# Odd layers of a hybrid diffusion step: one norm step per group, and both first w1 tiles for each block in turn

## The edit

`oproj` takes a list of how many norm pieces follow each of its eight groups, 1, 1, 1, 1, 2, 2, 2, 2 by default; the odd layers pass one each (for block 2, none behind the first group). Four pieces of block 0's norm are put into `s1` of block 2 and one behind each `s2` group of block 2. In `ffn_first` the order of the first w1 groups becomes tile 0 block 0, tile 1 block 0, tile 0 block 1, tile 1 block 1, and `w1_four` gets two norm pieces between its halves and one behind each of its four groups. `need` now drives only the oldest norm.

```diff
     def need(li, b):
         while (li, b) in unfinished:
-            drive(background)
+            if next(background[0], "end") == "end":
+                background.pop(0)
...
-    def oproj(l, b):
+    def oproj(l, b, norm=(1, 1, 1, 1, 2, 2, 2, 2)):
...
-            drive(background, 1 if dc < 4 else 2)
+            drive(background, norm[dc])
...
     def s1(l, *ts):
         for g0 in range(0, 4, 2):
             for t in ts:
                 o.step("s1", l, t, g0, o.bank("s1.y", l, t, g0))
-                drive(background, 1 if t > 3 and t < 8 and g0 else 0)
+                yield g0
...
-        s1(l, 4, 5, 6, 7)
+        for g0 in s1(l, 4, 5, 6, 7):
+            drive(background, g0 // 2)
...
-        both(s2(1), oproj(l, 0))
-        s1(l, 8, 9, 10, 11)
-        second = s2(2)
-        both(second, oproj(l, 1), second)
-        both(oproj(l, 2))
+        one = (1,) * 8
+        def paced(gen, n):
+            for i, got in enumerate(gen):
+                drive(background, n[i])
+                yield got
+        both(s2(1), oproj(l, 0, one))
+        for i, _ in enumerate(s1(l, 8, 9, 10, 11)):
+            drive(background, int(i in (2, 4, 5, 7)))
+        second = paced(s2(2), (1,) * 9)
+        both(second, oproj(l, 1, one), second)
+        both(oproj(l, 2, (0,) + (1,) * 7))
...
     def ffn_first(l, agen):
         def groups(fq, bs):
             for b in bs:
                 if fq == 0:
-                    w1_four(l, fq, b)
+                    w1_four(l, fq, b, two_steps)
                 for fl in range(4):
                     if fq:
                         w1_group(l, fq, b, fl)
-                    drive(background)
+                        drive(background)
...
-        groups(0, (0, 1))
+        groups(0, (0,))
+        groups(1, (0,))
+        groups(0, (1,))
         next(agen, None)
-        groups(1, (0, 1))
+        groups(1, (1,))
         groups(0, (2,))
```

More of the change, by code:

```diff
@@ L636, in ffn_second @@
                 if to_odd and b == 2 and i < 2:
-                    s1(l + 1, 2 * i, 2 * i + 1)
+                    for _ in s1(l + 1, 2 * i, 2 * i + 1):
+                        pass
                 if to_odd:
```

## The program it belongs to

```python
for l in range(4):
    sh1, sc1, g1, sh2, sc2, g2 = ada_mod(cond, w_ada[l], b_ada[l])
    h = x * (1 + sc1) + sh1
    if l % 2 == 0:
        mix = concat(lru_mixer(h), sgu_mixer(h)) @ w_out_ab[l // 2]
    else:                                   # real part of a 2-D DFT, then a linear map
        mix = fourier_mixer(h) @ w_out_c[l // 2]
    x = layer_norm(ALPHA * x + g1 * mix, ln_g[l, 0], ln_b[l, 0])
    h = x * (1 + sc2) + sh2
    f = square(relu(h @ ffn_w1[l])) @ ffn_w2[l]
    x = layer_norm(ALPHA * x + g2 * f, ln_g[l, 1], ln_b[l, 1])
```

## The kernel as it stood

| | before |
|---|---|
| median of three runs | 2118.72 us |
| profiled execution, its own time | 2139.36 us |
| its span (slowest core, core 6) | 2137.8 us |
| spans of the eight cores | 2094.1 to 2137.8 us |
| PE busy | 1954.6 us, 91% |
| DVE busy | 1111.3 us, 52% |
| ACT busy | 837.2 us, 39% |
| chain that ended last | PE 70%, DVE 13%, ACT 8%, DMA 6% |
| z step, DVE L1309, mean | 738 ns |
| multiply or subtract of a norm, DVE L1301, mean | 1173 ns |
| granted TensorE clock, core 6, 1750 to 1770 us | 0.74 |
| granted TensorE clock, core 6, 736 to 760 us | 0.81 |

### Its profile

One profiled execution on the slowest core, in us unless ns is written; L12 is line 12 of the kernel. 1 busy time (PEld: TensorE's weight loads), 2 busy tenths in 40 slices (PEclk: granted clock), 3 DMA queues, 4 the chain that ended last, 5 costly groups with the idle time before them and its releaser, 6 DMA issues.

```text
span 2137.8 us, 26552 instructions; the slowest of 8 cores (2094.1 to 2137.8 us)
## 1 busy us (share of the span) xinstructions
PE 1954.6 (91%) x11082; PEld 957.1 (45%) x11280; DVE 1111.3 (52%) x1729; ACT 837.2 (39%) x1306; POOL 202.9 (9%) x258
## 2 busy tenths in 40 slices
PE   2579889999999999999988888999999998999997
PEld 1234434444444544444433443444444554444446
DVE  0786674632256465332477867655124746642235
ACT  1773573420034443320268557543001454332013
POOL 1003001000000210000011030010000031000000
PEclk9789999999988889999999999999999999999999
DMA  9872377679562035776262625838456302323212
GB/s 192 159 129 39 57 133 109 101 117 138 99 158 65 1 60 99 128 120 108 43 109 40 109 40 100 155 64 155 79 96 180 84 1 40 64 55 58 41 40 100
DMA packets 32031, 195.88 MB, mean 92 GB/s; under 512 B 3596, under 2 KB 6180, under 8 KB 11304
## 3 DMA queue, kind: packets, MB, share of 16 engines
q0 software_dynamic: 23184, 163.85, 45.3%
q1 hardware_dynamic: 8728, 30.33, 4.2%
HBM read 351.64 MB, written 6.34 MB: 167 GB/s over the span
## 4 chain that ended last, share of the span: by engine, by line
PE 70%; DVE 13%; ACT 8%; DMA 6%; issue 3%; SPq 0%; POOL 0%; ACTq 0%; DVEq 0%
PE pb L952 69%; DVE XS L1301 4%; ACT BIG L1144 4%; DVE BIG L1309 3%; DVE BIG L1433 2%; DMA XS<-xin 2%; DMA RING<-w_ada 2%; DVE BIG L1301 1%; ACT BIG L1147 1%; ACT L1144 1%; DVE XS L1309 1%; ACT HB L1144 1%; DMA RING<-w_in_ab 1%; PE pb L1108 1%; DVE BIG L1306 1%
## 5 line engine op out<-in xcount | busy, mean ns | idle before, releaser
L952 PE MATMUL pb<-BIG,RING 128*128 128x512 bf16 (+1 forms) x3869 | 865.7, 379 | 11.9 <-DVE BIG L1301 3.0
L952 PE MATMUL pb<-HB,RING 128*128 128x512 bf16 x3565 | 823.8, 388 | 24.4 <-DVE BIG L1309 3.9
L952 PEld LDWEIGHTS pb<-BIG,RING 128*128 128x128 bf16 x3968 | 385.5, 99 | 434.3 <-issue 52.6
L952 PEld LDWEIGHTS pb<-HB,RING 128*128 128x128 bf16 x3648 | 360.1, 100 | 463.7 <-issue 49.3
L1309 DVE SCALAR_TENSOR_TENSOR XS<-pb,MOD,XS 128x512 f32<-128x512 f32 (+1 forms) x196 | 143.9, 738 | 519.1 <-PE pb L952 519.0
L1309 DVE SCALAR_TENSOR_TENSOR BIG<-pb,BIG 128x512 bf16<-128x512 f32 x384 | 258.2, 688 | 289.5 <-ACT BIG L1144 289.2
L1144 ACT ACTIVATE BIG<-pb 128x512 bf16<-128x512 f32 (+1 forms) x432 | 247.9, 596 | 386.2 <-PE pb L952 372.7
L1144 ACT ACTIVATE HB<-XS 128x512 bf16<-128x512 f32 (+1 forms) x196 | 121.5, 621 | 642.9 <-DVE XS L1309 629.9
L1301 DVE TENSOR_TENSOR XS<-XS,pb 128x1024 f32<-128x1024 f32 (+1 forms) x200 | 231.2, 1173 | 16.5 <-PE pb L1108 13.7
L952 PE MATMUL pb<-BIG 128*128 128x512 bf16 (+4 forms) x460 | 116.8, 389 | 55.8 <-ACT BIG L1147 31.7
L1144 ACT ACTIVATE HB<-XS,B2T,G2T 128x512 bf16<-128x512 f32 x168 | 127.3, 806 | 85.5 <-DVE XS L1301 85.5
(11 more groups left out here) (80 smaller groups left out, 890.9 us busy)
## 6 DMA issues: line engine op xcount, KB each, us to landing
RING<-ffn_w POOLq DMA_DIRECT2D x82, 1024.0 KB, 9.0
RING<-w_ada POOLq DMA_DIRECT2D x48, 1024.0 KB, 10.4
RING<-w_in_ab POOLq DMA_DIRECT2D x15, 1024.0 KB, 10.0
RING<-w_out_ab POOLq DMA_DIRECT2D x8, 1024.0 KB, 9.7
BIG<-pd SPq DMA_DIRECT2D x4, 2048.0 KB, 17.1
BIG<-w_out_c SPq DMA_DIRECT2D x4, 2048.0 KB, 8.0
XS<-xin SPq DMA_DIRECT2D x8, 512.0 KB, 38.4
yout<-XS SPq DMA_DIRECT2D x8, 512.0 KB, 2.8
```

The source lines that it names most:

```text
L952: return q.run(e.matmul(out, lhsT=lhsT, rhs=rhs, start=start, stop=stop, **kw))
```

## Forecast, written ahead of the run

TensorE was taken to bound both odd stages, stopping only where another engine is late. Layer 3's 10.6 us plus layer 1's 4.1 less 2.4 gave 12.3 us; 13.7 was taken: 2105 us, 8 in 10 between 2097 and 2114.

## Measured

The kernel now needs 1.0% less time.

The changed kernel took 2099.05 us in the median of five runs, against 2118.72 us. In two of the five runs the four cores of one die had a mean granted clock of 0.89 to 0.94 and the time was 2177.56 and 2246.95 us, so the ratios here leave such slow runs of either kernel out. The ratio is 0.9895 with a 95% interval of 0.9855 to 0.9934, that is 22 us off and a time of 2096.5 us.

The account below looks back on a forecast made before the run.

Parts of the forecast that it names:

- the two norm steps a group: Last four groups of a projection: VectorE owes 3.1 us against TensorE's 1.9, falls behind, and the sums stop TensorE 3.1 us.
- Layer 1 of this core loses only 2.3 and 1.8 us, 4.1 together: Layer 1 of the profiled core: the waits and lower clock counted as gain there, 4.1 us together.
- a new wait: Block 0's transposes, three Fourier groups (1.4 us) behind its statistics: about 1.2 us exposed in each layer, 2.4 in all.
- some microseconds more: Cores that run layer 1 at full clock may win this beyond the 12.3 us sum; 13.7 us was taken.
- the price of the statistics: VectorE's chain between a norm's statistics and its transposes was taken to need 2.6 us.
- the 2.6 us wait: Transposes after the first block of w1 wait for VectorE's chain; with w1 groups put between, the wait goes.
- the sum had 3.3: Layer 3: 3.3 us of clock loss counted as gain, beside 7.3 us of waits.
- sixteen matmuls: Layer 3, behind the stop at the sums: they take 5.61 us at the lower clock instead of about 3.8.
- The way to a slower kernel: Beside the third block, VectorE's new load stops TensorE over 2.5 us, lower clock following in both layers; slower 0.05.
- 4.3 us of VectorE against about 4: Three norm steps a Fourier round: VectorE's work per round against the time available, part of the case for a slower kernel.
- 2124 us: Time if, besides new stops, the clock is held down elsewhere in return for a denser TensorE.

## Review

### Why the prediction was right in direction and too small

**Main cause, shown.** TensorE waits less for VectorE and ScalarE around the norms (9.1 us before and 3.1 after in layer 3, on core 2, a typical one), and the lower clock that stood behind those waits went with them (10.2 us and none). The gain comes out of one stretch of each odd layer, from block 2's first Fourier step to its first w1 groups (median of the eight cores): 99.05 to 89.1 us in layer 1 and 99.65 to 88.9 us in layer 3, 20.7 us together, against 22 us by the ratio of 0.9895. Somewhat over half of it is waits of TensorE taken away, the rest is the lower clock that came behind them. On core 2, half of 10.2 us is 5.1, and 6.0 + 5.1 = 11.1 us against 10.9 us by which core 2's 99.8 us fell to 88.9. With block 0's norm spread alone the kernel took 0.9951 of the time before, with the new w1 part alone (the new order of the first w1 groups and the norm steps between their halves) 0.995.

The sum "85.8 us + waits + half of the time at the lower clock" fits most layer 3 stretches that were compared with it, one core of each kernel. Its 85.8 us is taken from the changed kernel (88.9 us less 3.1 of waits, no lower clock); it gives 100.0 for before (measured 99.8), 93.9 with block 0's norm paced alone (93.9), 94.6 with the new w1 part alone (94.7), 96.3 with all the pacing and the old w1 part (95.8). It is too high by about 1 us with all the pacing, the steps inside `w1_four` and the old order (93.5 against 92.5), where TensorE waited 4.6 us and the lower clock began 1 us before that wait ended; that overlap accounts for 0.5 us of it, and the rest is open. The half is seen by itself with all the pacing and the new w1 order but no norm steps between the halves of its groups: there layer 3 took 92.0 us on the two cores that stayed at full clock and 93.7 us on the six with 3.4 us of lower clock. The Trainium skill, page "TensorE: Matmul & The Clock Gate", section "Terms", puts the cost of throttled time at that time multiplied by one less the granted share, which is half of it at 0.5. By that rule, the trace agrees: 1.7 us for 3.4.

**Right: the two norm steps a group.** The prediction said that two norm steps and a z step behind each of the last projection groups (3.1 us against TensorE's 1.9) make VectorE late, that the sums behind them (TensorE's matmuls with ONESB, on ScalarE's squares) stop TensorE for 3.1 us, and that the clock falls after that. With block 0's norm alone spread over more places, one step each, this wait was 0 and the lower clock behind it was gone in all 16 stretches. VectorE's lateness is met where something is asked of it: with only the norm steps of block 2's projection moved by one group, the wait was 1.6 us and the whole kernel 11.9 us faster. The prediction did not name this second way, and the changed kernel uses both.

**Failed: layer 1 priced from one core.** The step that did most to make the forecast of 13.7 us too small was "Layer 1 of this core loses only 2.3 and 1.8 us, 4.1 together", less 1.2 us for a new wait. Layer 1 gave 9.95 us, not 2.9. The 4.1 us came from core 6, the slowest of the profiled execution. It ran that stage at a granted clock of 0.81, which made its projection groups 2.27 us long instead of 1.89, so VectorE was less late there and the waits shorter, while the stage itself took 103.3 us. Stages of layer 1 on that core in the kernel before (columns: length, busy time of PE, PEld, DVE, ACT, POOL, granted clock, DMA share, GB/s):

```profile
640.00:700.00 60.00, 59.21 (x268) 27.19 (x271) 36.34 (x50) 25.10 (x43) 5.89 (x6) 0.81 0.21 57
700.00:750.00 50.00, 47.46 (x271) 26.04 (x275) 22.21 (x31) 24.92 (x44) 14.53 (x12) 0.81 0.00 1
```

On core 2, at full clock, the same stage of the same execution has these waits, and 6.8 us of lower clock behind them:

```profile
PE pb L952 <- ACT HB L1144: 3.1, 2, 2.9
PE pb L1108 <- DVE LNS L1301: 2.6, 1, 2.6
PE pb L952 <- DVE XS L1309: 1.6, 1, 1.6
```

The prediction allowed "some microseconds more" for such cores and took 1.4; it was 7. The median of before, 2118.7 us, is far under that core's 2137.8, so it should not have stood for the timed runs.

**Failed: the price of the statistics, twice.** The prediction took 2.6 us as the length of the chain from the statistics to the transposes, and from it 1.2 us of a new wait in each layer beside block 2's Fourier groups. No such wait came. The chain alone is 1.2 us; VectorE in layer 3 of the changed kernel, block 0's norm:

```profile
1697.75 0.16 DVE L1319 TENSOR_SCALAR LNS<-pb 128x4 f32<-128x4 f32 x1 [4.28 <-PE pb L966]
1697.95 0.16 DVE L1315 TENSOR_TENSOR LNS<-LNS 128x4 f32<-128x4 f32 x1
1698.15 0.16 DVE L1323 SCALAR_TENSOR_TENSOR LNS<-pb,LNS 128x4 f32<-128x4 f32 x1
1698.58 0.18 DVE L1538 RECIPROCAL LNS<-LNS 128x4 f32<-128x4 f32 x1 [0.27 <-ACT LNS L1158]
1698.79 0.16 DVE L1315 TENSOR_TENSOR LNS<-LNS 128x4 f32<-128x4 f32 x1
```

It started at 1697.75 and ended at 1698.95, and the transposes ran at 1699.10 behind the last Fourier matmul. The rest of the 2.6 us was the queue ahead of the chain: before, it began only when four w1 epilogues were through. VectorE, layer 3, core 2, kernel before:

```profile
1754.96 2.48 DVE L1309 SCALAR_TENSOR_TENSOR BIG<-pb,BIG 128x512 bf16<-128x512 f32 x4 [1.91 <-ACT BIG L1144]
1757.37 0.15 DVE L1305 TENSOR_SCALAR LNS<-pb 128x4 f32<-128x4 f32 x1
```

For the same reason the third norm's wait did not go, as was forecast for "the 2.6 us wait": it is 2.0 us in the changed kernel, since its chain stands in VectorE's order behind epilogues of the w1 groups put between. So of the 2.6 and 2.3 us that were counted as gone in the two layers, about 0.6 us a layer went (2.6 to 2.0 on cores at full clock). The two errors partly cancel: 2.4 us of cost that never came against some 3.7 us of gain that didn't either. In layer 3 two terms left out or priced low made up for the rest: the 1.4 us wait for XS at the third block's w1 groups, which wasn't in the sum and went, and the lower clock, a loss of 4.3 us on core 6 itself (its stretch lost 10.7 us, 6.4 of them waits) where the sum had 3.3. The prediction counted the matmuls on both sides of the sums behind the wait but left out those sums (1.71 us against 0.95), and it took about 3.8 us for sixteen matmuls that take 3.61.

**The way to a slower kernel did not come.** It had three norm steps a round of Fourier and projection groups stop TensorE for over 2.5 us, with the lower clock behind. Its "4.3 us of VectorE against about 4" had VectorE right and TensorE wrong: in layer 3 of the changed kernel the rounds of TensorE there take 2.6 us (its projection groups start at 1700.62, 1703.23 and 1705.83) and those of VectorE 4.18 (z steps at 1702.63, 1706.81 and 1710.99). So VectorE does fall behind, but for two rounds only, and the longest wait there is 0.5 us; 15 of 16 stretches have no lower clock at all. For a clock held down elsewhere, which its 2124 us took in, no row gave a size.

**Why the parts do not add.** The pacing alone took 7.2 us off the stretches, the w1 part alone 9.1 us, both together 20.7. Pacing leaves five norm steps of block 1 for w1; in the old order they cost a 2.1 us wait with lower clock behind it. With all the pacing, both the order and the steps inside `w1_four` are needed: with the order and no steps inside, the stretches of both layers were 9.4 us longer than in the changed kernel, with the steps and the old order 7.7 us.

### What to carry to other kernels

Count a side engine's work per group of the bounding engine, bring it down to that group's length where its results are wanted soon, and then look at where its lateness is asked for (two rounds of 4.2 us against 2.6 cost 0.5 us here): moving the asking steps by one group was worth as much here as spreading a whole norm over other places (11.9 against 10.4 us). Price a wait together with the clock behind it, from a core that ran at full clock and not from the slowest one of a profile, and split a wait into the chain itself and the queue ahead of it before moving the chain.

### What the runs showed of the hardware

- The lower clock stood behind short waits and went with them. Before, it began 29 to 32 us into the stretch, behind the 3.1 us wait, in 12 of 16 stretches. With that wait removed alone it began only 53 to 56 us in, behind the 1.6 and 2.6 us waits (15 of 16); with the 2.6 us wait and the one for XS removed and the other two left, only 29 to 32 us in (13 of 16); in the changed kernel there is one of 16. No single wait of these was longer than 2.9 us.
- Equal waits did not always bring it. With the new w1 part alone three stretches had the same 3.1 us wait and stayed at full clock. With the norm steps of block 2's projection moved by one group, layer 1 had no lower clock on three cores (92.1 us), 3.4 us on one (93.6 us) and 6.8 us on four (94.8 to 95.0 us). What decides between them was not tried.
- Cores 6 and 7 of the kernel before held 0.81 for 158 and 159 us in and around layer 1's mixer (from 615 us on) while the six others, with the same matmuls, were at full clock in that stage apart from the short stretches above; in the profiled execution of the changed kernel no core did so. With all the pacing and the old w1 part one pair of cores stood out in three of nine executions (2129 to 2136 us at a mean granted clock of 0.958 to 0.962, the others at most 2109 us); no trace shows what those cores did. What brings it, and whether the denser TensorE has a part in that, is left open.
